# Quartered first and last weight blocks, a reordered last FFN and a shorter store in an eight-core encoder trunk

## What was changed

The first block and the last two of the stream (`PIECED`) are loaded and split in four quarters, each with its own semaphore. At the start, x is turned into columns by halves of the contraction (all rows of half 0 before half 1), and the first two blocks are multiplied by a loop with the quarter outside. The last FFN gets an order of its own, in which the down blocks of parts 5, 6 and 7 follow all gate and up blocks, with the folding and the products moved accordingly. Of v, 32 rows are stored by two transfers where 64 rows were stored by one.

```diff
+def own_ffn_order(blocks):
+    order = []
+    for c in range(blocks):
+        order += [("gate", c, 0), ("gate", c, 1), ("up", c, 0), ("up", c, 1)]
+        if 0 < c < blocks - 2:
+            order += [("down", c - 1, 0), ("down", c - 1, 1)]
+    return order + [("down", c, i) for c in range(blocks - 3, blocks) for i in range(2)]
...
+    PIECED = (0, COUNT - 2, COUNT - 1)
+    PIECES = 4
+    PIECE = CHUNK // PIECES
...
+        OWN_TURN_AFTER = {("gate", 1, 1): 0, ("gate", FC - 1, 1): FC - 2, ("down", FC - 3, 0): FC - 1}
+        OWN_TURN_AFTER.update({("down", c, 1): c + 1 for c in range(FC - 3)})
+        OWN_H_AT = {("up", 1, 0): 0, ("up", FC - 1, 0): FC - 2, ("down", FC - 2, 0): FC - 1}
+        OWN_H_AT.update({("gate", c + 2, 0): c + 1 for c in range(FC - 3)})
...
         def turn_banks(b, t):
-            return (banks[2 * t], banks[2 * t + 1]) if b <= 1 else (banks[4], banks[5])
+            if b == 0:
+                return banks[4 + 2 * t], banks[5 + 2 * t]
+            return (banks[2 * t], banks[2 * t + 1]) if b == 1 else (banks[4], banks[5])
...
+                if n in PIECED:
+                    for q in range(PIECES):
+                        at = slice(q * PIECE, (q + 1) * PIECE)
+                        sp.dma_start(raw[n % NRAW][:, at], a["weights"][n, :, at]).then_inc(piece_landed[n][q], 16)
+                    continue
...
+            def split_piece(n, q):
+                at = slice(q * PIECE, (q + 1) * PIECE)
+                act.wait_ge(piece_landed[n][q], 16)
+                if n >= NHI:
+                    act.wait_ge(w_used, n - NHI + 1)
+                act.activation(whi[:, n % NHI, at], raw[n % NRAW][:, at], ACT.Copy).then_inc(w_hi, 1)
...
                 if b == 0:
                     square_x(0, 0)
                     square_x(0, 1)
+                    first_x_columns(0)
                     split(0)
-                    x_columns(0, 0)
-                    x_columns(0, 1)
+                    first_x_columns(1)
                     split(1)
                     split(2)
                     return
...
-                    for t in range(2):
-                        x_gains(0, t)
-                    for t in range(2):
-                        x_lows(0, t)
-                    for n in range(AHEAD):
+                    first_x_gains(0)
+                    first_x_gains(1)
+                    first_x_lows(0)
+                    split(0)
+                    first_x_lows(1)
+                    for n in range(1, AHEAD):
                         split(n)
                     return
...
-                    pool.dma_start(outs["v"], v[OWN:P, :]).then_inc(v_stored, 16)
+                    length = outs["v"].shape[0] // STREAMS
+                    for j in range(STREAMS):
+                        first = OWN + j * (OWN // STREAMS)
+                        pool.dma_start(outs["v"][j * length:(j + 1) * length, :], v[first:first + length, :]).then_inc(v_stored, 16)
...
-            def first_columns_of_x(n, outs):
+            def first_columns_of_x(n, i, outs):
                 for part, columns in ((0, xhi), (0, xlo), (1, xhi)):
...
+                    pe.wait_ge(x_hi if columns is xhi else x_lo, 2 * i + 2)
+                    for k in range(4):
+                        pe.wait_ge(w_hi if part == 0 else w_lo, split_at(n, k if n in PIECED else None))
+                        for sub, out in enumerate(outs):
+                            mm = pe.matmul(out, w_part(n, k * BANK + sub * P, P)[part], columns[:, 4 * i + k, :],
...
+            def last_own_down(b, n):
+                c = FC - 1
+                pe.wait_ge(h_lo[b], c + 1)
+                for i in range(2):
+                    for q in range(PIECES):
+                        pe.wait_ge(w_lo, split_at(n + i, q))
+                        mm = down(b, n + i, c, 2 * i + q // 2, 1, q % 2)
+                        if (i, q) == (1, PIECES - 2):
+                            mm.then_inc(y_mm, 1)
+                    mm.then_inc(w_used, 1)
```

More of the change, by code:

```diff
@@ L85, in build_trunk, with order_at @@
     assert D == 2 * BANK and HEADS * DV == D and HEADS * DH == BANK and DH == P
-    order_of = {"ffn": ffn_order(FC), "gla": GLA_ORDER, "sgu": sgu_order(VB)}
+    order_of = {"ffn": ffn_order(FC), "own ffn": own_ffn_order(FC), "gla": GLA_ORDER, "sgu": sgu_order(VB)}
+    def order_at(b):
+        kind, _, _, rows = PLAN[b]
+        return order_of["own ffn" if kind == "ffn" and rows == OWN_ROWS else kind]
     chunk0 = [0]
-    for kind, _, _, _ in PLAN:
-        chunk0.append(chunk0[-1] + len(order_of[kind]))
+    for b in range(len(PLAN)):
+        chunk0.append(chunk0[-1] + len(order_at(b)))
     COUNT = chunk0[-1]
@@ L94, in chunk_at @@
     def chunk_at(b, piece):
-        return chunk0[b] + order_of[PLAN[b][0]].index(piece)
+        return chunk0[b] + order_at(b).index(piece)
     def used(b, *piece):
@@ L108, in width, with parts_of, split_at, landings @@
         return DK * RANK if n == Z_CHUNK else CHUNK
+    PIECED = (0, COUNT - 2, COUNT - 1)
+    PIECES = 4
+    PIECE = CHUNK // PIECES
+    def parts_of(n):
+        return PIECES if n in PIECED else 1
+    def split_at(n, q=None):
+        before = sum(parts_of(m) for m in PIECED if m < n) + n - sum(1 for m in PIECED if m < n)
+        return before + (parts_of(n) if q is None else q + 1)
+    def landings(n):
+        return 16 * sum(1 for m in range(n % NRAW, n + 1, NRAW) if m not in PIECED)
     def tokens(t):
@@ L213, in build_trunk @@
         landed = [sem(f"landed{i}") for i in range(NRAW)]
+        piece_landed = {n: [sem(f"piece_landed{n}_{q}") for q in range(PIECES)] for n in PIECED}
         w_hi, w_lo, w_used = sem("w_hi"), sem("w_lo"), sem("w_used")
@@ L316, in split @@
                     return
-                act.wait_ge(landed[n % NRAW], 16 * (n // NRAW + 1))
+                if n in PIECED:
+                    for q in range(PIECES):
+                        split_piece(n, q)
+                    return
+                act.wait_ge(landed[n % NRAW], landings(n))
                 if n >= NHI:
@@ L351, in x_columns, with first_x_columns @@
                     op.then_inc(x_hi, 1)
+            def first_x_columns(h):
+                k4 = slice(4 * h, 4 * h + 4)
+                for t in range(2):
+                    act.wait_ge(x_gain, 2 * h + t + 1)
+                    act.activation(xhi[:, k4, tokens(t)], z[:, t, :].rearrange("p (k c) -> p k c", c=P)[:, k4, :], ACT.Copy).then_inc(x_hi, 1)
             def boundary(b):
@@ L436, in h_out @@
                         act.activation(own_silu, banks[4 + c % 2][:, 0:4 * OWN], ACT.Silu).then_inc(up_done[b], 1)
-                for m, (what, c, i) in enumerate(order_of["ffn"]):
-                    if (what, c, i) == ("down", FC - 2, 0):
+                for m, (what, c, i) in enumerate(order_at(b)):
+                    if rows == OWN_ROWS and (what, c, i) in OWN_H_AT:
+                        h_out(OWN_H_AT[what, c, i])
+                    if (what, c, i) == ("down", FC - 2, 0) and rows != OWN_ROWS:
                         h_out(FC - 1)
@@ L447, in ffn @@
                     if (what, i) == ("gate", 1):
-                        if c == 1 and rows != ALL_ROWS:
+                        if c == 1 and rows == ACTIVE_ROWS:
                             h_out(0)
@@ L452, in ffn @@
                         h_out(0)
-                    if what == "down" and i == (0 if rows == ALL_ROWS else 1) and c + 2 < FC:
+                    if rows != OWN_ROWS and what == "down" and i == (0 if rows == ALL_ROWS else 1) and c + 2 < FC:
                         h_out(c + 1)
@@ L573, in _, with split_piece @@
         def _(dve):
+            def split_piece(n, q):
+                at = slice(q * PIECE, (q + 1) * PIECE)
+                dve.wait_ge(w_hi, split_at(n, q))
+                dve.tensor_tensor(wlo[n % NRAW][:, at], raw[n % NRAW][:, at], whi[:, n % NHI, at].bitcast(F32),
+                                  ALU.subtract).then_inc(w_lo, 1)
             def split(n):
@@ L576, in split @@
                     return
-                dve.wait_ge(w_hi, n + 1)
+                if n in PIECED:
+                    for q in range(PIECES):
+                        split_piece(n, q)
+                    return
+                dve.wait_ge(w_hi, split_at(n))
                 dve.tensor_tensor(wlo[n % NRAW][:, 0:width(n)], raw[n % NRAW][:, 0:width(n)],
@@ L631, in x_columns, with first_x_gains, first_x_lows @@
                 x_lows(b, t)
+            def first_x_gains(h):
+                k4 = slice(4 * h, 4 * h + 4)
+                dve.wait_ge(g_pre_in, 16)
+                for t in range(2):
+                    dve.wait_ge(xt_mm, 2 * t + h + 1)
+                    gain = g_pre[:, 0, k4].rearrange("p (k c) -> p k c", c=1).to_broadcast([P, 4, P])
+                    dve.tensor_tensor(z[:, t, :].rearrange("p (k c) -> p k c", c=P)[:, k4, :],
```

(63 more changed lines are left out.)

## The program it belongs to

```python
def swiglu_ffn(x, w_gate, w_up, w_down):
    return (jax.nn.silu(x @ w_gate) * (x @ w_up)) @ w_down
...
def block(x, s0, i):
    h = swiglu_ffn(rms_norm(x, norm_pre[i, 0]), ffn_w_gate[i, 0], ffn_w_up[i, 0], ffn_w_down[i, 0])
    x = x + 0.5 * rms_norm(h, norm_post[i, 0])
    hn = rms_norm(x, norm_pre[i, 1])
    # layer 0: gla_mixer; layer 1: sgu_mixer, which also returns its normalised v
    x = x + rms_norm(h, norm_post[i, 1])
    h = swiglu_ffn(rms_norm(x, norm_pre[i, 2]), ffn_w_gate[i, 1], ffn_w_up[i, 1], ffn_w_down[i, 1])
    x = x + 0.5 * rms_norm(h, norm_post[i, 2])
    return x, st
```

## Baseline

| quantity | value |
|---|---|
| time, median of 3 runs | 946.74 us (941.89 to 1013.98) |
| profiled execution, its own time | 943.01 us |
| its span (slowest core; all cores 935.8 to 941.0) | 941.0 us |
| TensorE matmul busy | 882.3 us (94%) |
| VectorE busy | 685.2 us (73%) |
| ScalarE busy | 576.7 us (61%) |
| bytes moved by one core's DMA | 264.14 MB, mean 281 GB/s |
| mean granted TensorE clock, by core | 0.977 to 0.984 |

### Profiler output for the unedited kernel

One profiled execution on the slowest core, in us unless ns is written; L12 is line 12 of the kernel. 1 busy time (PEld: TensorE's weight loads), 2 busy tenths in 40 slices (PEclk: granted clock), 3 DMA queues, 4 the chain that ended last, 5 costly groups with the idle time before them and its releaser, 6 DMA issues. The chain is left out here.

```text
span 941.0 us, 11363 instructions; the slowest of 8 cores (935.8 to 941.0 us)
## 1 busy us (share of the span) xinstructions
PE 882.3 (94%) x4638; PEld 733.8 (78%) x4638; DVE 685.2 (73%) x497; ACT 576.7 (61%) x482; POOL 28.4 (3%) x47
## 2 busy tenths in 40 slices
PE   4999999999999999899999899999699897988886
PEld 4999999999988776688888688888587775766665
DVE  5553554444457477888888898888799997987886
ACT  5444343344436674777776777777587876866664
POOL 2000000000001021100000000000000000000000
PEclk8999999999999999899999999999899998999999
DMA  9999766854665875999999999999999999999991
GB/s 278 289 336 336 249 192 191 226 181 142 191 195 149 231 224 144 282 329 332 330 337 330 336 340 332 338 335 331 342 334 338 327 328 320 339 340 336 331 337 49
DMA packets 37603, 264.14 MB, mean 281 GB/s; under 512 B 4464, under 2 KB 4736, under 8 KB 6128
## 3 DMA queue, kind: packets, MB, share of 16 engines
q1 hardware_dynamic: 36016, 257.33, 84.4%
q0 software_dynamic: 1536, 6.08, 2.6%
HBM read 261.30 MB, written 2.10 MB: 280 GB/s over the span
## 5 line engine op out<-in xcount | busy, mean ns | idle before, releaser
L578 DVE TENSOR_TENSOR wlo_sb<-raw_sb,whi_sb 128x2048 fp32r<-128x2048 f32 x245 | 556.2, 2281 | 191.6 <-ACT whi_sb L320 190.2
L320 ACT ACTIVATE whi_sb<-raw_sb 128x2048 fp32r<-128x2048 f32 x245 | 464.9, 1907 | 218.3 <-PE bank L971 93.4
L969 PE MATMUL bank<-whi_sb,xhi_sb 128*128 128x512 f32 x360 | 145.2, 403 | 2.1 <-DVE xlo_sb L626 2.1
L970 PE MATMUL bank<-wlo_sb,xhi_sb 128*128 128x512 f32 x360 | 143.1, 397 | 0.0
L971 PE MATMUL bank<-whi_sb,xlo_sb 128*128 128x512 f32 x360 | 143.0, 397 | 0.0
L1061 PE MATMUL bank<-xhi_sb,whi_sb 128*128 128x256 f32 x496 | 138.9, 280 | 0.0
L1063 PE MATMUL bank<-xhi_sb,wlo_sb 128*128 128x256 f32 x496 | 138.4, 279 | 0.0
L1062 PE MATMUL bank<-xlo_sb,whi_sb 128*128 128x256 f32 x496 | 138.4, 279 | 0.0
L969 PE MATMUL bank<-whi_sb,h_hi_sb 128*128 128x512 f32 x320 | 127.6, 399 | 5.8 <-DVE wlo_sb L578 5.8
L971 PE MATMUL bank<-whi_sb,h_lo_sb 128*128 128x512 f32 x320 | 126.4, 395 | 0.0
L970 PE MATMUL bank<-wlo_sb,h_hi_sb 128*128 128x512 f32 x320 | 126.3, 395 | 0.0
(11 more groups left out here) (190 smaller groups left out, 665.1 us busy)
## 6 DMA issues: line engine op xcount, KB each, us to landing
raw_sb<-weights SPq DMA_DIRECT2D x244, 1024.0 KB, 23.7
z_sb<-norm_post POOLq DMA_DIRECT2D x4, 512.0 KB, 10.8
x_sb<-x SPq DMA_DIRECT2D x2, 512.0 KB, 4.4
states_sb<-state POOLq DMA_DIRECT2D x1, 1024.0 KB, 10.9
state_out<-states_sb POOLq DMA_DIRECT2D x4, 256.0 KB, 11.6
v_out<-v_sb POOLq DMA_DIRECT2D x1, 768.0 KB, 9.9
consts_sb<-consts POOLq DMA_DIRECT2D x1, 384.0 KB, 17.7
row_table_raw_sb<-row_table POOLq DMA_DIRECT2D x1, 256.0 KB, 24.8
```

Of the source, the lines that this page charges most:

```text
L320: act.activation(whi[:, n % NHI, 0:width(n)], raw[n % NRAW][:, 0:width(n)], ACT.Copy).then_inc(w_hi, 1)
L578: dve.tensor_tensor(wlo[n % NRAW][:, 0:width(n)], raw[n % NRAW][:, 0:width(n)], whi[:, n % NHI, 0:width(n)].bitcast(F32), ALU.subtract).th ...
L969: pe.matmul(out, hi, w[0], start=start, stop=False)
L970: pe.matmul(out, hi, w[1], start=False, stop=False)
```

## Expected

TensorE was taken to bound the first 40% of the span and the DMA queue the rest until shortly before the end. Gains of 3.5, 1.3 and 3 us sum to 7.8 us, from 941.9 to 946.7 us: 937 us, range 932 to 943.

## On the chip

New time over old: 0.9947, so faster.

The changed kernel takes 940.71 us (median of 14 runs) against 944.39 us of the kernel before (14 runs). The ratio is 0.9947 with a 95% interval of 0.9932 to 0.9961, so about 5 us of 944 are gone, clear of noise and within 2%. The time forecast was 937 us, with a range of 932 to 943 us.

What follows compares the result with a forecast made beforehand.

Steps and rivals of the forecast that it cites:

- The start: First block: with half 0's columns and a quarter, the first product begins near 12.6 us instead of 16.38; 3.5 us counted.
- The store: Storing of v: 384 KB less of 264.14 MB moved, about 1.3 us of DMA time saved.
- The end: After the last landing: fold done earlier and quarters feeding the products, where the last split began at 927.08 us; 3 us less.
- The way to be slower: Kernel end: quarter transfers and the longer run of down products delay the last landing beyond all gains, ending near 952 us.

## Afterwards

### Why the prediction was right, and where one term was not

**Main cause.** The kernel is about 5 us faster, and most of that is because TensorE starts its first product some 3 us earlier and no later stage gives that back. With the new start alone the mean span of cores 4 to 7 fell by 4.4 us (plus or minus 1.6); with everything but the new start it fell by 1.7 us (plus or minus 1.9).

**The start (forecast: 3.5 us).** The step was that columns of one half and a quarter of the first block suffice, and that the shift passes through the TensorE-bound stretch into the DMA-bound one. The first product came at 13.4 us instead of 16.6 us (medians of eight cores; 12.6 us was forecast), the third block's first product 3.7 us earlier (slowest core of each), and the norm behind the first FFN 3.8 us earlier. The step held. Behind the first 94 us the DMA share of the first stretch is 4 to 8 tenths before and 5 to 8 after, so the loads there had room to come earlier too.

**The store (forecast: 1.3 us).** Storing half as much of v was never run alone. What is left without the start, 1.7 us with an interval that includes zero, has room for it, but does not show it. Two kernels with the new start and the old order, of which one also has the shorter store and quarters at the end, lie 2.3 us apart (plus or minus 1.6) with the same end stretch. But in their profiles the one with the shorter store leads by 1.7 us at the ninth block from the end, and by 1.1 us already ahead of the SGU, before any v is stored (means of cores 4 to 7). In the profiles the gain over before is 4.9 us ahead of the last FFN and 7.9 us at the ninth block from the end (medians of eight cores); what of these 3 us more is the store, and what is chance from one execution to the next, stays open.

**The end (forecast: 3 us less).** This is the step that failed. It said that an earlier fold and quarters would let the last products begin sooner. From the landing of the ninth block from the end to the last product, the kernel before took 33.2 us and the changed one 34.9 us (medians of eight cores): 1.7 us more, not 3 us less. Three things are seen:

- TensorE is behind the landings at the end, so a faster split frees nothing. Taking a third of its products out of the last six blocks made this stretch 4.2 us shorter on a core at the full clock, and the kernel 3.0 us (plus or minus 1.9). With the order of before, the stretch was 32.8 us with quarters and 32.9 us without. In the new order its medians over cores 4 to 7 were 33.7 to 35.9 us with quarters (three profiles) and 35.7 us without; what quarters give there is hidden by the fall of the clock told below.
- The new order makes that backlog longer. A down block has 12 products, a gate or up block 8. At 0.23 us each that is 2.8 against 1.9 us, so six down blocks at the end hold TensorE for 16.8 us, where the order of before ended with two up blocks and four down blocks, 15.0 us by the same count. On cores at the full clock that shows as little: the new order with quarters took 33.1 to 34.3 us in three profiles, the kernel before 32.9 to 33.5 us.
- The stretch ahead of it gets emptier. In the changed kernel TensorE was busy for 1.66 of 4.00 us on core 4, standing 2.35 us before the fold of part 6 (the small products that add the stacked halves of its gate and up results and turn them into columns), and then ran at 1.2 GHz, where products start 0.43 us apart instead of 0.23 to 0.24 us. In the profile four of eight cores had such a fall, with a stretch of 35.9 to 36.3 us; the four without had 33.1 to 33.8 us, so the fall costs some 2.4 us. In the kernel before no core had one there. The Trainium skill, page "TensorE: Matmul & The Clock Gate", section "What's actually happening", says that the clock is set by how busy the engine has been recently; by that rule an order that first starves TensorE and then floods it can pay twice. The trace agrees in part: the four cores that fell had stood 1.94 to 2.35 us at that fold and the four others 1.08 to 1.64 us, but in a repeat of the same kernel a core stood 2.61 us there and kept the full clock. So the length of that wait alone does not decide, and what does stays open.

I had read the end from the last split, which began behind the fold, and not from TensorE, which in the kernel before was busy for 13.5 of the last 14 us (core 4). That row was the one to read.

**The sum.** I forecast 7.8 us and 937 us. The median came out 3.7 us lower than before, at 940.71 us; by the ratio, 0.9947, it is about 5 us. With the end at its measured size instead of 3 us less, 3.5 and 1.3 us less 1.7 us would have been 3.1 us; the start alone gave 4.4 us (plus or minus 1.6). That the time still lies inside 932 to 943 us is therefore partly luck: the end was 4.7 us worse than its term, and the range was wide enough for it. Besides, the metric is the slowest core. In the profile the median of the cores fell by 5.9 us (939.7 to 933.8), the slowest by only 3.9 us (941.0 to 937.1), since its loads ran later than those of the others: its ninth block from the end was split at 898.3 us, the median core's at 892.7 us. That is one execution each; in the repeat of the whole change the slowest of cores 4 to 7 fell by 5.4 us (plus or minus 1.8), no less than their mean.

**The way to be slower** that I named, quarters and down blocks that delay the last landing, did not come: the landings came earlier, not later. The cost of the down blocks was real, but on TensorE. The order is the part of the change that could be left out: with the order of before and all else kept, the mean span was 6.7 us (plus or minus 1.4) below that of before, against 4.7 us (plus or minus 1.6) of the whole, and the two intervals overlap. Against the new order with whole last blocks, run beside it, it was 2.1 us shorter (plus or minus 1.8), and the end stretch was 32.8 us, against 35.7 us there and 34.7 us in the whole change.

### What to carry to other kernels

Before a tail is cut, ask which engine works last without a gap: if it is not the one that waits for the landing, finer transfers may buy nothing (here 32.8 us with them and 32.9 us without, in the order of before), and the order of the work should leave that engine the least, not the most, behind the last landing. A head start in a stretch that an engine bounds is worth its full size even when a DMA-bound stretch follows, as long as the loads in the first one wait for buffers: here 4.4 us (plus or minus 1.6) came through to the end. And work moved out of a stretch leaves a gap there; look whether the clock holds through it.

### What the runs showed of the hardware

In the end of the changed kernel the granted clock fell to half on some cores and not on others, in one execution: cores 0, 4, 5 and 7 had it, with 35.9 to 36.3 us for the same work that took the others 33.1 to 33.8 us. On core 4 a product of 512 columns started every 0.43 us at the lower level. The Trainium skill, page "TensorE: Matmul & The Clock Gate", section "Wait — 56ns, not 53.3ns?", gives 426.7 ns for that at 1.2 GHz, which the trace bears out, and 215.7 ns at 2.4 GHz, where this kernel's rows have 0.23 to 0.24 us.
